# PEER layer: the last two token blocks by dense products with both expert tables instead of gathers

## What was changed

Blocks 6 and 7 no longer gather, so that 48 turns are left. Their 256 tokens are multiplied with the whole table u, 128 tiles of 128 experts (transposed on the host, 512 KB each), in the steps from turn 32 to the middle of turn 43; ScalarE takes the gelu of all 16,384 x 256 results, which are stored to DRAM in chunks of 8 tiles. The experts of these tokens are picked beside turns 32 to 39, and their gates are spread to a dense 128 x 128 table for each token by products of one-hot rows (64 groups of 4 tokens), and stored to DRAM as well. In the last 36 steps gates and activations come back, VectorE multiplies them, and TensorE multiplies the result with the whole table v, 128 tiles through ten buffers, into four PSUM banks. The late query slabs arrive in halves, and use fewer PSUM banks. Every block's sum now lies in the same four banks.

```diff
+DENSE = 2
+GB = NB - DENSE
-TURNS = NB * PH
+TURNS = GB * PH
...
+U0 = 32 * STEPS
+V_STEPS = 36
+U_STEPS = TURNS * STEPS - U0 - V_STEPS
+PICK0 = 32 * STEPS
+PICK_PARTS = 4
+NT = NKEY
+CH = 8
+GROUPS = DENSE * P // 4
+USLOTS = 6
+VSLOTS = 10
+HALF_CH = CH // 2
+NQ = NT // HALF_CH
+G_STEP0 = PICK0 + DENSE * PH * PICK_PARTS - U0
+G_STEPS = 24
+KEPT = 2
...
+        u_slot = [at(kib, KD, P) for kib in (80, 84, 88, 72, 76, 68)]
+        v_raw = [at(kib, D) for kib in (168, 172, 176, 180, 64, 92, 68, 72, 76, 80)]
...
         def y_bank(pb):
-            return 4 if pb > BLK and pb % 2 == 1 else 0
+            return 0
...
+            def load_u(n):
...
+                if n >= USLOTS:
+                    wait_again(sp_eng, u_used, n - USLOTS + 1)
+                sp_eng.dma_start(u_slot[n % USLOTS].rearrange("p a b -> p (a b)"), ut_d[n, :, :]).then_inc(u_in[n % USLOTS].sem, 16)
...
+            def load_v(n):
...
+                if n >= VSLOTS:
+                    wait_again(sp_eng, v_used, n - VSLOTS + 1)
...
+                e = v_expert(n) * P
+                sp_eng.dma_start(v_raw[n % VSLOTS], uv_d[e:e + P, D:2 * D]).then_inc(v_in[n % VSLOTS].sem, 16)
...
+            def load_g(c, part):
...
+                bs, e = slice(8 * part, 8 * part + 8), v_chunk(c) * CH * 16
+                src = g_d[bs, :, e:e + CH * 16].rearrange("a p b -> p a b")
+                sp_eng.dma_start(g_in[c % 2][:, bs, :], src).then_inc(g_loaded[c % 2].sem, 16)
+
+            def load_act(q):
...
+                wait_again(sp_eng, v_used, HALF_CH * (q - 3))
...
+            def u_tile(n):
...
+                if n >= 4 and n % 2 == 0:
+                    wait_again(pe, act_ready, n // 2 - 1)
+                wait_again(pe, u_in[n % USLOTS], 16 * (n // USLOTS + 1))
+                o = n % 2 * 2 * P
+                for k in range(KD):
+                    last = nc.tensor.matmul(ps[:, 5 + n % 4 // 2, o:o + 2 * P], u_slot[n % USLOTS][:, k, :],
+                                            x1T[:, BLK - DENSE:BLK, k, :], start=(k == 0), stop=(k == KD - 1),
+                                            skip_group_check=True)
+                last.then_inc(u_used.sem, 1)
+
+            def g_group(i):
...
+                for q in range(4):
+                    last = nc.tensor.matmul(ps[:, (4, 7)[i % 2], q * P:(q + 1) * P], hot[:, i % 2, q, 0:P],
+                                            hot[:, i % 2, q, P:2 * P], start=True, stop=True, skip_group_check=True)
+                last.then_inc(g_psum.sem, 1)
+
+            def v_tile(n):
+
+                if n == 0:
+                    wait_again(pe, act_ready, NT // 2)
+                    wait_again(pe, g_read, GROUPS)
+                q, i = divmod(n, HALF_CH)
+                if i == 0:
+                    wait_again(pe, w_mul, q + 1)
+                wait_again(pe, v_in[n % VSLOTS], 16 * (n // VSLOTS + 1))
+                for j in range(DENSE):
+                    js = slice(j * P, (j + 1) * P)
+                    for h in range(2):
+                        hs = slice(h * HALF, (h + 1) * HALF)
+                        last = nc.tensor.matmul(ps[:, 4 + 2 * j + h, :], act_q[q % 4][:, i, js], v_raw[n % VSLOTS][:, hs],
+                                                start=(n == 0), stop=(n == NT - 1))
+                last.then_inc(v_used.sem, 1)
...
             for t in range(TURNS):
                 for g in range(STEPS):
-                    if t % PH == 0 and 1 <= t // PH <= BLK and g == 0:
-                        merge(t // PH - 1)
-                    if t % PH == 0 and t // PH > BLK and g == 1:
+                    if t % PH == 0 and t >= PH and g == 0:
                         merge(t // PH - 1)
...
+                    dense(t * STEPS + g - U0)
                     experts(t, g)
-            merge(NB - 1)
+            merge(GB - 1)
...
+            def hot_group(i):
...
+                nc.vector.tensor_tensor(hot[:, i % 2, :, 0:P], iota128[:, :].unsqueeze(1).to_broadcast([P, 4, P]),
+                                        picksT[:, j, 1, t0:t0 + 4].unsqueeze(2).to_broadcast([P, 4, P]), ALU.is_equal)
+                for q in range(4):
+                    t = t0 + q
+                    last = nc.vector.tensor_scalar(hot[:, i % 2, q, P:2 * P], iota128[:, :], picksT[:, j, 0, t:t + 1],
+                                                   picksT[:, j, 2, t:t + 1], ALU.is_equal, ALU.mult)
...
-            y_out(NB - 1)
+            y_out(GB - 1)
             for part in range(4):
-                finish(NB - 1, part)
+                finish(GB - 1, part)
+            for j in range(DENSE):
+                dense_finish(j)
```

More of the change, by code:

```diff
@@ L78, in link, with __init__, wait_again @@
             wait_alone(self.eng, self.sem, self.base + self.n, self.started)
+class Again:
+    def __init__(self, sem, spent):
+        self.sem, self.spent = sem, spent
+def wait_again(eng, again, value):
+    eng.wait_ge(again.sem, again.spent + value)
 def wait_alone(eng, sem, value, started):
@@ L179, in slab_in_turn, with g_first, g_full, v_chunk @@
     return t - 30 + LATE_SLAB if 30 <= t < 30 + PH + ALONE_LATE else None
-def build(nc, xT_d, x_d, w_proj_d, w_v_d, w_mix_d, w_out_d, slabs_d, uv_d, cols_d, bv_d,
-          b_out_d, ln1_g_d, ln1_b_d, ln2_g_d, ln2_b_d, out_d):
+U0 = 32 * STEPS
[13 more added lines that the diff above has]
+KEPT = 2
+def g_first(o):
+    return GROUPS * o // G_STEPS
+def g_full(i):
+    return G_STEP0 + next(o for o in range(1, G_STEPS + 1) if g_first(o) >= GROUPS // 16 * (i + 1))
+def v_chunk(c):
+    return (c - KEPT) % (NT // CH)
+def v_expert(n):
+    return v_chunk(n // CH) * CH + n % CH
+def u_first(s):
+    return NT * s // U_STEPS
+def v_first(v):
+    return NT * v // V_STEPS
+def w_step(q):
+    return U_STEPS + max(v for v in range(V_STEPS) if v_first(v) <= q * HALF_CH)
+def dense_head(k):
+    return (1 + k // DENSE) % PH
+def build(nc, xT_d, x_d, w_proj_d, w_v_d, w_mix_d, w_out_d, slabs_d, uv_d, ut_d, cols_d, bv_d,
+          b_out_d, ln1_g_d, ln1_b_d, ln2_g_d, ln2_b_d, g_d, act_d, out_d):
     ctx = ExitStack()
@@ L322, in build @@
         quad_eye = at(204.5, QUAD)
+        u_slot = [at(kib, KD, P) for kib in (80, 84, 88, 72, 76, 68)]
+        v_raw = [at(kib, D) for kib in (168, 172, 176, 180, 64, 92, 68, 72, 76, 80)]
+        act_out = [at(8 * i, CH, DENSE * P) for i in range(2)]
+        act_q = [at(4 * i, HALF_CH, DENSE * P) for i in range(4)]
+        g_in = [at(16 + 8 * i, 16, CH * 16) for i in range(2)]
+        g_out = [at(168 + 8 * i, NKEY, 16) for i in range(2)]
+        hot = at(16, 2, 4, 2 * P)
+        d_onehot = at(25, TOPK, 2 * TOPK)
+        d_cand = at(27, TOPK, TOPK)
+        picks = at(28, DENSE, 3, P)
+        picksT = at(25, DENSE, 3, P)
+        d_top_v = at(31, 2, TOPK)
+        d_top_s = at(31.125, TOPK)
+        d_soft = at(31.1875, TOPK)
+        d_den, d_rden = at(31.25, 1), at(31.2578125, 1)
+        d_top_i = at(31.3125, 2, TOPK).bitcast(U32)
+        d_pos = at(31.4375, TOPK).bitcast(U32)
+        d_pos_ab = at(31.5, TOPK, 2).bitcast(U32)
+        dense_y = [at(64 + 4 * j, D) for j in range(DENSE)]
         def small(name, shape, dt=F32):
@@ L477, in build @@
         rows_spread = sem("rows_spread")
+        slab_late_in = [Again(wgate_in[i], 16 * KD) for i in range(2)]
+        u_in = [Again(xT_in[i], 32 if i < PAIRS else 16) for i in range(USLOTS)]
+        u_used = Again(z_done, 32)
+        act_ready = Again(rest_done, 32)
+        act_stored = [Again(wout_in[i], 16) for i in range(2)]
+        d_step = Again(beta_done, 32)
+        d_shifted = Again(stick_done, 32)
+        d_exp = Again(att_done, 32)
+        picked = Again(turned, 32)
+        picks_turned = Again(v_done, 4)
+        picks_ready = Again(v_read, 4)
+        hot_ready = Again(att_kq_done, 32)
+        g_psum = Again(av_done, 16)
+        g_read = Again(out_read, 4)
+        g_stored = [Again(wv_in, 16), Again(bv_in, 16)]
+        v_in = ([Again(wbranch_in[i], 32) for i in range(4)] + [Again(xT_in[i], 16) for i in (6, 7)]
+                + [Again(w_in[i], 128) for i in range(4)])
+        v_used = Again(branch_done, 8)
+        g_loaded = [Again(wconv_in[i], 64) for i in range(2)]
+        act_loaded = [Again(u_in[i].sem, u_in[i].spent + 16 * len(range(i, NT, USLOTS))) for i in range(4)]
+        w_mul = Again(mix_step, 8)
         block = ctx.enter_context(nc.Block())
@@ L666, in _ @@
             sp_eng.wait_ge(wout_done, BLK + 3)
-            load_slab(LATE_SLAB)
+            for half in range(2):
+                load_slab_late(LATE_SLAB, half)
             load_x(BLK + 3)
[L669 to L675, removed]
-            for half in range(2):
-                hs = slice(half * HALF, (half + 1) * HALF)
-                sp_eng.wait_ge(out_ready, NB + half)
-                sp_eng.dma_start(out_d[row_of(NB - 1):row_of(NB - 1) + P, hs], pre2[:, hs]).then_inc(stored, 16)
@@ new lines, in load_g @@
+            def load_g(c, part):
```

(210 more changed lines are left out.)

94 lines of the change are left out of this document (76 added, 18 removed).

## The program it belongs to

```python
q = (xb @ w_q).astype(jnp.float32).reshape(TOKEN_BLOCK, PEER_HEADS, 2, PEER_HALF)
s1 = jnp.einsum('thd,hkd->thk', q[:, :, 0], k1)          # 128 keys each
s2 = jnp.einsum('thd,hkd->thk', q[:, :, 1], k2)
v1, i1 = lax.top_k(s1, PEER_TOPK)                        # PEER_TOPK = 16
v2, i2 = lax.top_k(s2, PEER_TOPK)
...
top_s, pos = lax.top_k(cand_s, PEER_TOPK)                # of 16 x 16 pairs
idx = jnp.take_along_axis(cand_i, pos, axis=-1)          # i1 * 128 + i2
gate = jax.nn.softmax(top_s, axis=-1)
u = expert_u[idx]                                        # 16384 x 1024
vv = expert_v[idx]                                       # 16384 x 1024
act = jax.nn.gelu(jnp.einsum('td,thkd->thk', xb, u).astype(jnp.float32), approximate=False)
return jnp.einsum('thk,thkd->td', (gate * act).astype(xb.dtype), vv)
...
x = layer_norm(DEEPNORM_ALPHA * x + y_peer, ln2_g[l], ln2_b[l])
```

## Where the time went without the edit

| | us |
|---|---|
| median of 3 runs (lowest, highest) | 3086.9 (3086.31, 3091.88) |
| profiled execution, span | 3085.0 |
| PE busy | 2081.4 (67%) |
| DVE busy | 2314.1 (75%) |
| ACT busy | 1153.7 (37%) |
| POOL busy | 1339.0 (43%) |
| moved by DMA | 1172 MB, mean 380 GB/s |

### One profiled run, no edit

How to read it: one execution, slowest core, us unless ns; L and a number is a source line. 1 busy time by engine, 2 the same in 40 slices (tenths; PEclk the granted TensorE clock), 3 DMA queues, 4 the chain that set the end, 5 groups by cost and what they waited for, 6 DMA issues and landing times. The chain is left out here.

```text
span 3085.0 us, 54203 instructions
## 1 busy us (share of the span) xinstructions
PE 2081.4 (67%) x20660; PEld 830.9 (27%) x20660; DVE 2314.1 (75%) x4890; ACT 1153.7 (37%) x3376; POOL 1339.0 (43%) x1175
## 2 busy tenths in 40 slices
PE   9999878787987777678889767654344434443443
PEld 7777433232323333323323222210000000000000
DVE  7965678999789898967668766667776767677764
ACT  3353243333445455534334343333333333333222
POOL 0000244444445555633434444445555555555553
PEclk9999989888987877789989888875555555555555
DMA  4113799999999999999999999999999999999997
GB/s 163 60 64 137 275 413 405 419 416 409 415 421 417 419 417 420 417 421 421 419 420 410 420 421 421 419 419 419 418 419 418 418 420 419 417 417 419 417 419 303
DMA packets 167847, 1172.07 MB, mean 380 GB/s; under 512 B 18357, under 2 KB 18485, under 8 KB 31034
## 3 DMA queue, kind: packets, MB, share of 16 engines
q0 software_dynamic: 147456, 1073.81, 84.1%
q1 hardware_dynamic: 20154, 95.01, 7.9%
HBM read 1164.55 MB, written 4.19 MB: 379 GB/s over the span
## 5 line engine op out<-in xcount | busy, mean ns | idle before, releaser
L727 POOL DMA_INDIRECT arena_high<-uv_dram,idx_now x1024 | 1273.4, 1244 | 1381.9 <-PE ps L1002 1196.2
L2033 DVE SCALAR_TENSOR_TENSOR arena_high<-arena_low,arena_high 128x1024 f32<-128x1024 f32 x1024 | 1242.2, 1224 | 581.1 <-DMA arena_high<-uv_dram,idx_now 572.3
L1002 PE MATMUL ps<-arena_high 32*32 32x512 f32 x16384 | 820.5, 835 | 937.3 <-ACT arena_high L1489 933.3
L1480 ACT ACTIVATE gcol<-hcol 128x2 f32<-128x2 f32 x512 | 104.0, 203 | 1581.6 <-DVE arena_high L2033 1581.3
L1002 PEld LDWEIGHTS ps<-arena_high 32*32 32x32 f32 x16384 | 136.6, 119 | 1483.0 <-ACT arena_high L1489 1402.9
L1489 ACT ACTIVATE arena_high<-arena_high,wcol 128x32 f32<-128x32 f32 x1024 | 272.9, 313 | 16.7
L963 PE MATMUL ps<-arena_low 128*128 128x512 f32 (+1 forms) x512 | 253.2, 637 | 0.2 <-issue 0.2
L1482 ACT ACTIVATE wcol<-gcol,arena_high 128x1 f32<-128x1 f32 x1024 | 245.6, 287 | 16.9
L722 POOL CAST idx_now<-arena_high 128x8 uint32<-128x8 f32 x128 | 62.4, 488 | 209.1 <-DVE arena_high L2019 208.6
L963 PEld LDWEIGHTS ps<-arena_low 128*128 128x128 f32 x512 | 101.9, 213 | 168.8 <-issue 159.2
L1141 PE MATMUL ps<-arena_low 128*128 128x512 f32 x256 | 126.0, 638 | 0.0
(11 more groups left out here) (207 smaller groups left out, 2546.9 us busy)
## 6 DMA issues: line engine op xcount, KB each, us to landing
arena_low<-slabs_dram SPq DMA_DIRECT2D x20, 1152.0 KB, 10.0
arena_high<-uv_dram,idx_now POOLq DMA_INDIRECT x1024, 12.5
arena_low<-w_mix_dram SPq DMA_DIRECT2D x8, 1536.0 KB, 11.5
arena_high<-w_proj_dram SPq DMA_DIRECT2D x16, 512.0 KB, 3.2
arena_high<-w_mix_dram SPq DMA_DIRECT2D x8, 1024.0 KB, 5.0
arena_low<-w_proj_dram SPq DMA_DIRECT2D x16, 512.0 KB, 11.7
arena_high<-w_mix_dram SPq DMA_DIRECT2D x8, 512.0 KB, 7.0
arena_high<-w_out_dram SPq DMA_DIRECT2D x2, 2048.0 KB, 9.6
```

What stands on the lines that cost most here:

```text
L727: pool.indirect_dma_start(out=ring[:, s % RING, :], out_offset=None, in_=uv_d, in_offset=bass.IndirectOffsetOnAxis(ap=idx_now[:, s:s + 1], ...
L1002: last = nc.tensor.matmul(ps[out:out + QUAD, y_bank(t // PH) + turn, :], diag[rows, s % DIAGS, :], ring[rows, s % RING, cs], start=fresh, ...
L1480: steps.link(nc.scalar.activation(gcol[:, s0:s0 + 2], hcol[:, s0:s0 + 2], ACT.Gelu))
L2033: last = nc.vector.scalar_tensor_tensor(out=ring[:, s % RING, 0:D], in0=x1[c][:, j, :], scalar=1.0, in1=ring[:, s % RING, 0:D], op0=ALU.mu ...
```

## Timing with the edit

The kernel now needs 0.93% less time.

| | before | after |
|---|---|---|
| median of 4 runs, us | 3087.26 | 3058.77 |
| lowest, highest, us | 3086.31, 3091.88 | 3054.91, 3063.77 |
| span of the profiled execution, us | 3085.0 | 3058.8 |
| PE busy, us | 2081.4 | 2689.5 |
| DVE busy, us | 2314.1 | 2140.8 |

The ratio is 0.9907, with a 95% interval from 0.9893 to 0.9921: the kernel became 28.5 us faster.

What follows compares the result with a forecast made beforehand. TensorE was taken to bound the kernel from turn 32 on: 1300 us of work, 25 of waits and 30 of tail make 1355, against 1318 before; predicted 3125 us, range 3045 to 3205.

Steps and rivals of the forecast that it cites:

- The queues as the limit no longer: From turn 32 on: 71 MB less traffic saves 170 us at 419 GB/s, leaving the DMA 1133 us, below TensorE's 1300.
- TensorE's sum of work: From turn 32 on: both tables 947 us, gathered experts 159, late queries and scores 128, spreading products 66; sum 1300 us.
- The sign: From turn 32 on, 1355 us, 37 more than before; chances: slower 0.62, same 0.08, faster 0.30.
- The clock as a result of the load: TensorE from turn 32 on: its clock, down to 0.51 before the change, should go up again as its idle time ends.
- Waits and tail: Waits at the two merges and the hand-over to the second table, 25 us; tail for three blocks' normalization, 30 us.
- The way to a faster kernel: TensorE almost without a gap, clock 1.0 from 0.93: 1300 us becomes 1210, end near 3010 us; faster overall 0.30.

## Looking back

### Why the prediction was wrong

The prediction said that TensorE would take over from the queues as the limit, and that its work would come to about what the whole stretch had taken: 1355 us from turn 32 on against 1318, so 37 us slower. The limit was named rightly, the sum was 63 us too long, and that turned the sign.

The main cause of the measured outcome: from 1767 us on, near the start of turn 32, a stretch that the gathers had set at 1318 us is now set by TensorE's fp32 products at 1292 us, 1230 of them busy. That TensorE sets it is shown. The change took 3058.8 us. With half of the second table's products left out it took 2995.3 us, with half of the first table's 3027.0, while with half of both tables' bytes left out it took 3042.1, and TensorE worked on as fully as in the change.

- The queues as the limit no longer: right. With 67 MB less to fetch, beside the second table they ran at 291 GB/s instead of 363, and the stretch from its first product to the end took 509 us instead of 510. They are not far behind, though: TensorE's two halves, 225 and 232 us of products, gave back only 63 and 32 us before late tiles or the gathers' 418 GB/s stopped the gain.
- TensorE's sum of work: the step that failed. The prediction took a product of 512 columns, which shows as two instructions, at 44.4/48 = 0.925 us and a step of gathered experts at 72.3/58 = 1.25 us, from a stretch of the kernel before in which TensorE had been busy 287 of 330 us. It added such prices up to 1300 us of an engine that never rests, and the engine was busy 1230 us. Three things took 82 us off:
  - Longer series of products, 30 us. The price of 0.925 us came from series of 8 instructions. In the change they come in series of up to 32, and both tables took 917 us instead of 947. The clock has no part in this: the series of 8 that were priced ran at full speed, 3.70 us each, with the granted clock at 1.00 around them, and series of 8 take 3.70 us in the change too. Why longer series are cheaper is not shown.
  - Edges counted twice, 29 us. The groups of the change sum to 917 + 150 + 114 + 69 + 9 = 1259 us and the engine was busy 1230, since one series' busy time runs on into the next. The prediction's prices were busy times of groups, and it added them up as if they stood end to end.
  - The clock, at most some 23 us. Experts took 150 us instead of 159, queries and scores of the late slabs 114 instead of 128. These prices did hold work at half speed: 2.02 us for a step beside the usual 1.14. The prediction said in the same breath that the clock would rise, but left the prices as they were.

  Against these stand 12 us that it had too little: 69 instead of 66 for the products that spread the gates, and 9 of merges and small products that it did not count.
- The sign: with the clock put right alone, 1355 would have become 1332 at best, still slower than 1318; the two terms ahead of it together bring 1355 to 1296.
- The clock as a result of the load: right, and shown in both directions. With the first table's products halved it fell to 0.90 to 0.92, and the same 192 query instructions took 98.8 us instead of 88.8. With 540 products, needed by nobody, put beside the gathers of the kernel before, it rose from 0.51 to 0.97, and the kernel took 3084.1 us beside 3088.0. The granted clock is a mean over a stretch of two levels, 1.2 and 2.4 GHz (the Trainium skill, "TensorE: Matmul & The Clock Gate", Part 1, has the same two); 0.93 says that part of that stretch ran at half speed, and not which products did.
- Waits and tail: nearly right. 25 and 30 us were forecast, 62 us of idle time were measured, 14.0 of them at the hand-over, where VectorE stood before the spread gates' return from DRAM with the next experts' dot products behind it.
- The way to a faster kernel that the prediction named was a clock of 1.0 and hardly a gap, with 1300 us of work becoming 1210 and an end near 3010; measured were 1230 and 3058.8. That 1210 lies close is in good part luck: it took 90 us off for the clock, which gave some 23, and most of the rest came from longer series and from edges that the sum had counted twice.

### What to carry to other kernels

When a change makes TensorE the limit, take a price from series of products as long as those that it will be used for, and count from the start of one series to the start of the next. Here a product cost 0.925 us in series of 8 instructions and 0.875 in series of 32 at the same clock, and the groups' busy times summed to 1259 us for 1230 of work. Before a mean clock of 0.93 is blamed or put right, see whether the very products that were priced ran slow; here those with the largest share of the sum had been priced at full speed. An engine that waits for gathers at half clock has more room than its busy share says, because what it does already gets cheaper when work is added. Where two limits lie close together, as here, where 457 us of products taken away in two runs gave back 95, only a change that lightens both gains more than the distance between them.

### What the runs showed of the hardware

A DMA share of 1.00 is no proof that the queues are the limit. Beside the second table it read 1.00 at 363 GB/s while TensorE set the pace; with half of the bytes it read 0.85 at 291 GB/s and the pace was the same, and with TensorE relieved it read 1.03 at 395 GB/s. The Trainium skill says as much in "Perfetto Trace Analysis", Identifying the Most-Contended Engine: for the DMA go by the use of the memory's bandwidth, "since 16 DMA engines make occupancy misleading". The same section calls the busy share of products no good measure of how near TensorE is to its ceiling. Whether TensorE is the limit of a stretch is another question, and in this case a busy share of 100%, 440 of 440 us, went with TensorE as the limit.

A busy microsecond of TensorE is no fixed amount of work either. At a granted clock of 1.00 an fp32 product of 512 columns took 0.925 us where 8 instructions followed each other without another group's between them, 0.88 where 24 did and 0.875 where 32 did.
